# Beginning each next stage of a four-layer trunk on two of four token blocks, with the first weight units in buffers shared with attention, and the convolution's diagonals made by ScalarE

### Which function is being tuned?

```python
def _layer_norm(x, g, b):
    mu = jnp.mean(x, axis=-1, keepdims=True)
    var = jnp.mean(jnp.square(x - mu), axis=-1, keepdims=True)
    return (x - mu) * lax.rsqrt(var + LN_EPS) * g + b

def _diff_attention(x, wqkv, wo, lam, subln_g, cos, sin, lambda_init):
    q, k, v = jnp.split(x @ wqkv, 3, axis=-1)
...
    a = p[:, :, 0] - lam_full * p[:, :, 1]
...
    o = _rms_norm(o, subln_g) * (1.0 - lambda_init)
    return o.reshape(B, S, N_HEADS * 2 * HEAD_DIM) @ wo

def _conformer_conv(x, pw1_w, pw1_b, dw_w, dw_b, ln_g, ln_b, pw2_w, pw2_b):
    a, gate = jnp.split(x @ pw1_w + pw1_b, 2, axis=-1)
    h = a * jax.nn.sigmoid(gate)
    h = causal_depthwise_conv(h, dw_w) + dw_b
    h = jax.nn.silu(_layer_norm(h, ln_g, ln_b))
    return h @ pw2_w + pw2_b

def _multiscale_pool(x, pool_w, pool_b, pool_scale):
...
    y = jnp.einsum('bsgc,gcd->bsgd', pooled, pool_w)
    return (y.reshape(B, S, D) + pool_b) * pool_scale

def _swiglu(x, w13, w2):
    g, u = jnp.split(x @ w13, 2, axis=-1)
    return (jax.nn.silu(g) * u) @ w2

def reference(x, ...):
    for i in range(DEPTH):
...
        x = _layer_norm(ALPHA * x + h, ln1_g[i], ln1_b[i])
        x = _layer_norm(ALPHA * x + _swiglu(x, ffn_w13[i], ffn_w2[i]), ln2_g[i], ln2_b[i])
    return x
```

### What was edited?

Where a stage follows a normalisation directly (six times after the start: all but the step into pooling), it now begins with its first three units on the two blocks that are transposed first. TensorE does each of these units in two parts: the columns of the first two blocks (256 columns in up and pw1, two token blocks in v), placed between and after the transposes of the last two blocks, and the columns of the other two blocks after the wait for all of xT. In up and pw1 the first tiles go to the PSUM banks of the two blocks that are ready (`up_bank`).

The first two units of such a stage have slots of their own (f_hi, f_lo) outside the ring, at the addresses of prob, diff and diffT of attention, which the convolution uses for diagonals and the pooling mixer for its weight. They are cut ahead of the normalisation instead of at its end (into the feed-forward after pooling, on VectorE, before its last block); the third is cut near the end. The loads of the pooling weight wait for the units that lay there.

The diagonals of the convolution are made by ScalarE, after the gates of pw1, where GpSimd made them before, the first 16 at the start of the stage. The loop of pw1 on TensorE goes through the same function as up. The load of pw2's bias is issued one sub-layer earlier.

The diff, cut to its core:

```diff
     return at, n
+AHEAD = 2
+AHEAD_STAGES = ("v", "pw1", "up")
+def ahead_starts():
+    at, _ = first_units()
+    return sorted(n for (i, stage), n in at.items() if stage in AHEAD_STAGES)
+def ahead_place(u):
+    for n, start in enumerate(ahead_starts()):
+        if start <= u < start + AHEAD:
+            return n, u - start
+    return None
+def ring_number(u):
+    return u - AHEAD * sum(start <= u for start in ahead_starts())
+def slot_user_before(u):
+    place = ahead_place(u)
+    if place:
+        return ahead_starts()[place[0] - 1] + place[1] if place[0] else None
+    for before in range(u - RING, -1, -1):
+        if not ahead_place(before) and ring_number(before) == ring_number(u) - RING:
+            return before
+    return None
+def up_bank(i, stage):
+    return 4 if order_of(2 * i + (stage == "up") - 1) == ORDER else 0
+def first_half(b):
+    return slice(2 * P, SEQ) if order_of(b - 1) == ORDER else slice(0, 2 * P)
+def second_half(b):
+    return slice(0, 2 * P) if order_of(b - 1) == ORDER else slice(2 * P, SEQ)
 def column_layout():
     at, n = {}, 0
...
         return ctx.enter_context(nc.semaphore(name))
+    shared0 = -(-nc.sbuf_base // 32) * 32
+    prob = sb("prob", [P, 2, 2, SEQ])
+    diff = sb("diff", [P, 2, SEQ])
+    diffT = sb("diffT", [P, 2, SEQ])
+    f_hi = nc.alloc_sbuf_tensor_at("f_hi", [P, AHEAD, UNIT], f32r, offset=shared0)
...
     var_eps = sb("var_eps", [P, 2])
     rstd = sb("rstd", [P, 2])
     neg_half = sb("neg_half", [P, TB])
-    prob = sb("prob", [P, 2, 2, SEQ])
-    diff = sb("diff", [P, 2, SEQ])
-    diffT = sb("diffT", [P, 2, SEQ])
     neg_max = sb("neg_max", [P, 2, 2])
     den = sb("den", [P, 2, 2])
...
                 n += FC
         return n
+    def weight_hi(u):
+        place = ahead_place(u)
+        return f_hi[:, place[1], :] if place else w_hi[:, ring_number(u) % RING, :]
+    def weight_lo(u):
+        place = ahead_place(u)
+        return f_lo[:, place[1], :] if place else w_lo[:, ring_number(u) % RING, :]
     def loaded(u):
         return 16 * (u // RING + 1)
...
             pool.dma_start(lam_all[:, j, :], lam[j:j + 1, :].to_broadcast([P, 4 * HD])).then_inc(lam_loaded, 16)
         pool.wait_ge(setup_pool, 1)
-        def diagonals(c):
-            n0 = sum(PE_TAPS[:c])
-            for k in range(PE_TAPS[c]):
-                n = n0 + k
-                if n >= DIAGS:
-                    pool.wait_ge(diag_used, n - DIAGS + 1)
-                at = col["dw_w", 0] + c * CONV_W + k
-                nc.gpsimd.tensor_scalar(diag[:, n % DIAGS, :], ident, cols[:, at:at + 1], 1.0,
-                                        ALU.mult, ALU.mult).then_inc(diag_done, 1)
         steps = 0
         heads = 0
         for i in range(DEPTH):
...
             step = 0 if i is None else i * scale
             turns = 0 if i is None else i * (16 * (scale // RING))
             act.wait_ge(raw_loaded[r], turns + loaded(u))
-            if u >= RING:
-                act.wait_ge(w_used, step + (u - RING + 1))
-            nc.scalar.activation(w_hi[:, r, :], raw[:, r, :], ACT.Copy).then_inc(w_hi_done, 1)
+            if slot_user_before(u) is not None:
+                act.wait_ge(w_used, step + (slot_user_before(u) + 1))
+            nc.scalar.activation(weight_hi(u), raw[:, r, :], ACT.Copy).then_inc(w_hi_done, 1)
         def split_a(src, slot):
             nc.scalar.activation(a_hi[:, slot, :], src, ACT.Copy).then_inc(a_hi_done, 1)
...
                 return
             if to_pooling(b):
                 act.wait_ge(a_lo_done, chunks_before(i, "down") + FC)
+            else:
+                if b % 2 and MIXER[i % 3] == "pooling":
+                    act.wait_ge(pw_done, 1)
+                for k in range(AHEAD):
+                    split_w(next_unit(i, half) + k)
             for s in range(TB):
                 if s == TB - 1 and not to_pooling(b):
-                    for k in range(LEAD):
-                        split_w(next_unit(i, half) + k)
+                    split_w(next_unit(i, half) + AHEAD)
                 transposed(b, s)
...
                 blocks(i, 0)
             elif mixer == "convolution":
                 c0 = col["pw1_b", i // 3] + KD
+                tap_at = [col["dw_w", i // 3] + c * CONV_W + k for c in range(KD) for k in range(PE_TAPS[c])]
+                def diagonal(n):
+                    if n >= DIAGS:
+                        act.wait_ge(diag_used, n - DIAGS + 1)
+                    nc.scalar.activation(diag[:, n % DIAGS, :], ident, ACT.Copy,
+                                         scale=cols[:, tap_at[n]:tap_at[n] + 1]).then_inc(diag_done, 1)
                 up(i, "pw1", KD, ACT.Sigmoid, lambda c: cols[:, c0 + c:c0 + c + 1])
                 nc.scalar.activation(warm[:, :], neg_half[:, 0:1], ACT.Silu).then_inc(setup_act, 1)
                 w0 = unit0[i, "pw2"]
-                for c in range(LEAD, RING):
-                    split_w(w0 + c)
+                act.wait_ge(col_loaded, 16)
+                for n in range(sum(PE_TAPS)):
+                    if n == DIAGS:
+                        for c in range(LEAD, RING):
+                            split_w(w0 + c)
+                    diagonal(n)
                 for s, t in enumerate(ORDER):
                     act.wait_ge(cnormed, s + 1)
...
         def blocks(i, half, last_unit):
             b = 2 * i + half + 1
             onward = b < 2 * DEPTH and not to_pooling(b)
+            from_pooling = b % 2 and MIXER[i % 3] == "pooling"
+            def split_ahead():
+                for k in range(AHEAD):
+                    split_w(next_unit(i, half) + k)
+            if onward and not from_pooling:
+                split_ahead()
             for s in range(TB):
+                if s == TB - 1 and from_pooling:
+                    split_ahead()
                 normalise(i, half, s, last_unit)
                 if s and onward:
                     transposed(b, s - 1)
             if onward:
-                for k in range(LEAD):
-                    split_w(next_unit(i, half) + k)
+                split_w(next_unit(i, half) + AHEAD)
                 transposed(b, TB - 1)
...
             u0, g0 = unit0[i, "up"], gated_before(i, "up")
+            bank = up_bank(i, "up")
             def pair(c, it=None):
-                for k in range(2):
+                for k in range(1 if c == 0 else 0, 2):
                     split_w(u0 + 2 * c + LEAD + k, it)
                 dve.wait_ge(gate_done, (0 if it is None else it * 2) + (g0 + c + 1))
                 dve.wait_ge(w_used, (0 if it is None else it * RING) + (u0 + 2 * c + 2))
                 dst = hid[:, c * SEQ:(c + 1) * SEQ] if it is None else hid[:, bass.ds(it * (2 * SEQ) + c * SEQ, SEQ)]
-                nc.vector.tensor_tensor(dst, gate[:, c % 2, :], ps[:, 2 * (c % 2) + 1, :], ALU.mult).then_inc(gated, 1)
-            with dve.Fori(0, FC // 2) as it:
-                pair(0, it)
-                pair(1, it)
+                nc.vector.tensor_tensor(dst, gate[:, c % 2, :], ps[:, bank + 2 * (c % 2) + 1, :], ALU.mult).then_inc(gated, 1)
+            pair(0)
+            pair(1)
+            with dve.Fori(0, FC // 2 - 1) as it:
+                pair(2, it)
+                pair(3, it)
             down(i, "down", FC, 0)
             blocks(i, 1, unit0[i, "down"] + FC - 1)
...
         def up_unit(u, bank, it=None, part=None):
-            r = u % RING
             if part != 1:
                 split_ready(u, it)
             ks = range(KD) if part is None else range(part * KD // 2, (part + 1) * KD // 2)
             for k in ks:
-                w = [x[:, r, k * P:(k + 1) * P] for x in (w_hi, w_lo)]
+                w = [x[:, k * P:(k + 1) * P] for x in (weight_hi(u), weight_lo(u))]
                 m = exact(ps[:, bank, :], w, (xT_hi[:, k, :], xT_lo[:, k, :]), k == 0, k == KD - 1)
             if part != 0:
                 m.then_inc(w_used, 1)
+        def up_columns(u, bank, at):
+            split_ready(u)
+            for k in range(KD):
+                w = [x[:, k * P:(k + 1) * P] for x in (weight_hi(u), weight_lo(u))]
+                m = exact(ps[:, bank, at], w, (xT_hi[:, k, at], xT_lo[:, k, at]), k == 0, k == KD - 1)
+            return m
         def up(i, stage, n):
-            u0, g0 = unit0[i, stage], gated_before(i, stage)
+            u0, g0, bank = unit0[i, stage], gated_before(i, stage), up_bank(i, stage)
+            b = 2 * i + (stage == "up")
             def pair(c, it=None):
                 if g0 + c >= 2:
                     pe.wait_ge(gated, (0 if it is None else it * 2) + (g0 + c - 1))
                 for s in range(2):
-                    up_unit(u0 + 2 * c + s, 2 * (c % 2) + s, it)
-            pair(0)
-            pair(1)
-            with pe.Fori(0, n // 2 - 1) as it:
-                pair(2, it)
-                pair(3, it)
+                    up_unit(u0 + 2 * c + s, bank + 2 * (c % 2) + s, it)
+            turned(b)
+            for k in range(AHEAD + 1):
```

(114 more changed lines are left out.)

### Where does the old version spend its time?

One profiled execution on the slowest core, in us unless ns is written; L12 is line 12 of the kernel. 1 busy time (PEld: TensorE's weight loads), 2 busy tenths in 40 slices (PEclk: granted clock), 3 DMA queues, 4 the chain that ended last, 5 costly groups with the idle time before them and its releaser, 6 DMA issues.

```text
span 2527.9 us, 28695 instructions
## 1 busy us (share of the span) xinstructions
PE 2290.3 (91%) x10496; PEld 1858.2 (74%) x10496; DVE 1125.8 (45%) x1530; ACT 658.8 (26%) x995; POOL 167.3 (7%) x168
## 2 busy tenths in 40 slices
PE   6888679999989888999999799999888767999998
PEld 5655467888877787888888688888665546788886
DVE  2366463223357996222335522233535645322335
ACT  2233322222322102222221222232223332222221
POOL 0000010000014231100001000000000001000000
PEclk9899789999999999999999899999889978999999
DMA  5111014333224102433321233332211101433231
GB/s 176 51 34 42 17 51 116 100 100 93 99 60 131 60 18 68 141 100 94 97 99 59 84 100 97 91 103 91 92 51 34 42 17 50 117 100 99 86 105 58
DMA packets 256385, 203.40 MB, mean 80 GB/s; under 512 B 6224, under 2 KB 235600, under 8 KB 256320
## 3 DMA queue, kind: packets, MB, share of 16 engines
q1 hardware_dynamic: 252688, 189.49, 24.8%
q0 software_dynamic: 3632, 13.02, 1.7%
HBM read 200.39 MB, written 2.10 MB: 80 GB/s over the span
## 4 chain that ended last, share of the span: by engine, by line
PE 61%; issue 25%; DVE 12%; POOL 2%; ACT 0%; POOLq 0%; DVEq 0%; ACTq 0%
PE ps L959 20%; PE ps L960 20%; PE ps L961 20%; DVE hid L858 5%; POOL rstd L391 2%; DVE stats L680 1%; DVE w_lo L632 1%; DVE x_nat L690 1%; DVE x_nat L678 1%; DVE xT_lo L698 1%; PE ps L1296 1%; PE ps L1026 0%; DVE mean_var L682 0%; PE ps L1249 0%; DVE hid L854 0%
## 5 line engine op out<-in xcount | busy, mean ns | idle before, releaser
L959 PE MATMUL ps<-xT_hi,w_hi 128*128 128x512 f32 x1792 | 719.2, 401 | 21.1 <-DVE xT_lo L698 13.1
L960 PE MATMUL ps<-xT_lo,w_hi 128*128 128x512 f32 x1792 | 710.8, 397 | 0.0
L961 PE MATMUL ps<-xT_hi,w_lo 128*128 128x512 f32 x1792 | 709.2, 396 | 0.0
L632 DVE TENSOR_TENSOR w_lo<-raw,w_hi 128x1024 fp32r<-128x1024 f32 x352 | 425.2, 1233 | 375.4 <-ACT w_hi L405 374.9
L405 ACT ACTIVATE w_hi<-raw 128x1024 fp32r<-128x1024 f32 x352 | 369.8, 1057 | 714.9 <-PE ps L961 712.1
L959 PEld LDWEIGHTS ps<-xT_hi,w_hi 128*128 128x128 f32 x1792 | 345.6, 193 | 95.3 <-issue 15.7
L961 PEld LDWEIGHTS ps<-xT_hi,w_lo 128*128 128x128 f32 x1792 | 344.7, 192 | 73.8
L960 PEld LDWEIGHTS ps<-xT_lo,w_hi 128*128 128x128 f32 x1792 | 345.7, 193 | 70.8
L946 DVE TENSOR_TENSOR hid<-gate,ps 128x512 f32 x88 | 60.5, 687 | 709.7 <-PE ps L961 709.7
L959 PE MATMUL ps<-w_hi,a_hi 128*128 128x512 f32 x832 | 327.0, 393 | 10.8 <-ACT a_hi L408 10.8
L960 PE MATMUL ps<-w_lo,a_hi 128*128 128x512 f32 x832 | 325.2, 391 | 0.0
(11 more groups left out here) (114 smaller groups left out, 1708.2 us busy)
## 6 DMA issues: line engine op xcount, KB each, us to landing
raw<-in_w SPq DMA_DIRECT2D x264, 512.0 KB, 4.0
raw<-in_wqkv SPq DMA_DIRECT2D x48, 512.0 KB, 3.8
raw<-in_pw SPq DMA_DIRECT2D x24, 512.0 KB, 4.4
raw<-in_wo SPq DMA_DIRECT2D x16, 512.0 KB, 3.5
ln_gb<-in_g POOLq DMA_DIRECT2D x8, 512.0 KB, 4.1
ln_gb<-in_b POOLq DMA_DIRECT2D x8, 512.0 KB, 5.6
x_nat<-in_x SPq DMA_DIRECT2D x4, 512.0 KB, 6.3
out<-x_nat SPq DMA_DIRECT2D x4, 512.0 KB, 2.6
```

The costliest lines, as they stand in the source:

```text
L632: nc.vector.tensor_tensor(w_lo[:, r, :], raw[:, r, :], w_hi[:, r, :].bitcast(f32), ALU.subtract).then_inc(w_lo_done, 1)
L959: nc.tensor.matmul(dst, lhs[0], rhs[0], start=start, stop=False, skip_group_check=check)
L960: nc.tensor.matmul(dst, lhs[0], rhs[1], start=False, stop=False, skip_group_check=check)
L961: return nc.tensor.matmul(dst, lhs[1], rhs[0], start=False, stop=stop, skip_group_check=check)
```

### How long did it take before?

| | |
|---|---|
| time, median of 3 runs | 2528.84 us (2527.17 to 2531.03) |
| the profiled execution's own time | 2529.83 us |
| span of the profiled execution | 2527.9 us |
| mean granted TensorE clock over the span | 0.948 of full speed |
| PE (TensorE matmul) busy | 2290.3 us, 91% of the span |
| DVE (VectorE) busy | 1125.8 us, 45% |
| ACT (ScalarE) busy | 658.8 us, 26% |
| POOL (GpSimd) busy | 167.3 us, 7% |
| DMA moved | 203.40 MB, mean 80 GB/s |

### What did the forecast say?

TensorE bounds the kernel, and between stages VectorE's normalisation does. Gains of 27 (three feed-forward entries), 10 (v), 6 (after pooling) and 6 us (convolution) sum to 49 us, so 2480 us, range 2462 to 2503.

### What happened to the run time?

Faster: a run takes 2.2% less time than it did.

The changed kernel takes 2473.28 us (2472.34 to 2473.66), against 2529.94 us of the kernel before in the same comparison: a ratio of 0.9776 (95% interval 0.976 to 0.9793), 56.7 us less. Its span in the profile is 2471.7 us. TensorE's mean granted clock is 0.963 where it was 0.948.

The account below looks back on a forecast made before the run.

Parts of the forecast that it names:

- the diagonals: In the convolution: moving them from GpSimd to ScalarE gains 0 us, as they are off the chain.
- The size of one entry: Into each of three feed-forwards: three half units fit before the fourth block is ready, gaining about 9 us.
- the strongest way to the other side: At stage entries: 256-column matmuls cost 0.23 us like 512-column ones, bound by weight load; about 2546 us; chance of slower 0.04.
- The clock: Into a feed-forward: twelve matmuls at about 0.43 us before they come at 0.23; the slow matmuls' 2.4 us counted.
- v of attention: Entry into v: the early start gains 10 us, as its matmuls keep their width.
- After pooling: Into the feed-forward after pooling: VectorE's two cuts precede the last block, so the gain is 6 us.
- The step that failed: the convolution: Into the convolution: VectorE's taps carry the chain to its end, so only the earlier start counts, 6 us.

### Why was the prediction near in sum, and where a step failed?

**The main cause.** TensorE did not wait any more for the last two of four token blocks at the six places where a stage follows a normalisation. With its matmuls alone put back to whole units after the wait, and everything else of the change kept, the kernel took 2525.6 us, 52.3 us more than the changed kernel's 2473.28 and within 4.6 us of the kernel before. The early start carries the gain; the separate buffers and the early cuts are what it needs, and give nothing alone: the convolution gained 8.3 us without the early start, mostly by the moved diagonals, and the rest of that kernel was 3.7 us slower than the kernel before. The parts overlap: 52.3 us for the early start and the 10.7 us for the diagonals (below) sum to more than the 56.7 us gained.

**The size of one entry.** The prediction put 9 us on an entry into a feed-forward: three half units with matmuls at about half of 0.23 us fit between the second block's xT_lo and the last one's. Measured: 9.4, 8.4 and 9.8 us. The 256-column matmuls came 0.12 us apart, against 0.23 for 512 columns. So the strongest way to the other side, that a narrow matmul is bound by its weight load and costs as much as a wide one, did not come true. (The prediction's sum for this case took 5.5 us at each place, where its own end times, 407.5 and 401.8 us, are 5.7 apart; that moves its 2546 us by 1.) The margin may be small: from 384 to 392 us, amid the narrow matmuls, TensorE's weight load was busy 8.00 of 8 us.

**The clock.** The prediction counted 2.4 us an entry for matmuls at 0.43 us that would be at 0.23. A run settles it in which TensorE did two half units in the gap, threw them away and did them again: it took 2513.45 us, 12.2 less than with whole units after the wait alone, and its granted clock in the gap was 1.00 instead of 0.52. By the stages' times the clock is worth 2.6 us or so at a feed-forward's entry, and the work moved the other 5.4 to 6.8 us; over the whole kernel 40.2 us separate that run from the changed kernel. The Trainium skill, page "TensorE: Matmul & The Clock Gate", section "What's actually happening", says that the array's clock is gated by how busy it has been and knows two states, 1.2 and 2.4 GHz. The traces agree: matmuls of 512 columns at 0.43 and 0.23 us.

**v of attention.** 10 us predicted, 11.2 measured, of which 1.4 came with whole units after the wait too.

**After pooling.** 6 us predicted, 5.2 measured, and for the reason given: VectorE's two cuts stand before the last block's normalisation. In the trace TensorE waits 10.7 us for the cut and then begins at its lower clock (256 columns in 0.21 us). ScalarE's cut of the same unit, 1.04 us, also stands on the chain there, ahead of the first block's xT. With whole units after the wait this place even lost 3.9 us.

**The step that failed: the convolution.** The prediction gave it 6 us for the earlier start and 0 for the diagonals, as they were off the chain, and said that VectorE's taps carry the chain to the end. Measured: 12.7 us, and TensorE's taps end the stage. With the early start taken out the stage still gained 8.3 us, so the earlier start gave 4.4. Moving the diagonals, put at 0, is the larger part: alone, in the kernel before, it took the time from 2530.18 to 2522.98 us, and with GpSimd making them in the changed kernel the time rose from 2473.28 to 2483.96 and the stage gained only 2.9 us. GpSimd was off the chain by its waits, but not without an effect on it. Its 16 diagonals and the load of pw2's bias came ahead of the residual's scaling, and so the scaling ran beside VectorE's first taps. In time order the kernel before shows VectorE

```profile
784.07 10.84 DVE L858 SCALAR_TENSOR_TENSOR hid<-hid,cols 128x512 f32<-128x512 f32 x7
```

while GpSimd works on the residual until 792.0:

```profile
780.51 3.24 POOL L380 TENSOR_TENSOR x_nat<-x_nat,mix_gb 128x1024 f32<-128x1024 f32 x1
...
789.30 2.70 POOL L380 TENSOR_TENSOR x_nat<-x_nat,mix_gb 128x1024 f32<-128x1024 f32 x1
```

In the changed kernel the residual is done at 766.8 and the seven taps take half of that:

```profile
767.09 5.48 DVE L927 SCALAR_TENSOR_TENSOR hid<-hid,cols 128x512 f32<-128x512 f32 x7
```

The Trainium skill, page "SBUF — State Buffer", section "Who interferes with whom", says that a VectorE instruction with two SBUF inputs contends with a GpSimd instruction that reads SBUF. The traces agree for the 128x1024 operations: eleven taps took 1.74 us each beside them with GpSimd making the diagonals in the changed kernel, and 7.37 us in all where GpSimd is idle. Beside the first 16 diagonals of 128x128 seven taps took 0.78 us each there, about what they take when GpSimd is idle (5.48 us in all). Beside the later diagonals the last taps were slowed a little, to a mean of 795 ns in the kernel before from 744 in the changed kernel. So of the 10.4 us that the 170 taps take less in the changed kernel, 5.4 are gained on the first seven and most of the rest on the last 90 or so.

**A small term that was not counted.** At the end of the convolution, ahead of the next feed-forward, the early cuts wait for their weights: ScalarE's cut waits on the chain for a load of 5.50 us, and VectorE's normalisation starts behind it. From the convolution's first statistics to that normalisation the changed kernel takes 46.0 us (908.76 to 954.75), the kernel before 43.6 (932.69 to 976.32). The three other kernels with early cuts take 45.6 to 45.9 us, with a load of 5.1 to 5.5 us on the chain; the kernel before with only the diagonals moved takes 43.9 and has no load there. So the early cuts cost some 2 us of the convolution's gain.

The sum was 49 us and the measured gain 56.7; 6.7 of the missing 7.7 us are the convolution's. The terms of the other five places came within 1.2 us.

### What carries over to other kernels?

Where an engine waits at a stage's boundary for the last of several blocks, divide the next stage's first work by blocks and begin it on those that are ready; the price is read from the spacing of the narrower instructions (here 0.12 against 0.23 us), and the gain has two parts, the work moved and the clock that a busy TensorE keeps. An engine that is off the chain of waits can still lengthen it: look at what runs beside the chain's instructions, and compare the duration of one and the same instruction with and without company. Work placed ahead of a normalisation on the same engine did not pay by itself here: with nothing begun early it cost 3.9 us after pooling, and some 2 us where its load had not landed.

### What was not expected of the hardware?

How much a busy GpSimd slowed VectorE's taps (each with two SBUF inputs) differed widely with what GpSimd did. Beside its 128x1024 operations on SBUF they ran at 1.74 us each. Beside the first 16 of its 128x128 multiplications by a column, seven taps ran at 0.78 us each, no slower than without; there it was GpSimd that took longer, 11.92 us for the 16 against 9.27 in the kernel before, where they ran ahead of the taps. Beside the later ones of these, the last taps, which run in two interleaved streams, averaged 795 ns against 744 without. Whether the size of GpSimd's operations, their kind or the spacing of the taps decides was not tried. Two cuts of 128x1024 on VectorE took 4.32 us beside the residual's operations in the changed kernel, and 2.35 us without them.
